# Eight PSUM banks for the first unit of a hybrid decoder layer, and two token tiles issued behind landed ones

**Profile.** The page is one execution under the profiler, slowest core; times in us unless marked ns, Lnnn a source line. Parts: engine busy times, 40 slices in busy tenths (PEclk is TensorE's granted clock), DMA queues, the critical chain, the costliest instruction groups (busy, mean ns, idle before and its releaser), DMA issues.

```text
span 2358.6 us, 40842 instructions; the slowest of 8 cores (2353.2 to 2358.6 us)
## 1 busy us (share of the span) xinstructions
PE 2203.2 (93%) x15452; PEld 1461.5 (62%) x15452; DVE 789.5 (33%) x1762; ACT 528.6 (22%) x1214; POOL 200.9 (9%) x190
## 2 busy tenths in 40 slices
PE   3789999998999999989999979999999999999993
PEld 2566666665666666656666646666666666666662
DVE  3644545555434323412223441121113111311155
ACT  3323343434535534211111211000100001001031
POOL 0000000000000010211110000010001000100100
PEclk9999999999999999989999989999999999999997
DMA  9547646586455556978878537566756675766466
GB/s 228 158 60 133 116 122 109 131 118 140 87 74 99 88 70 95 136 96 77 81 79 125 66 46 75 66 80 79 79 60 85 71 77 64 91 77 74 57 73 145
DMA packets 393918, 223.38 MB, mean 95 GB/s; under 512 B 139872, under 2 KB 389232, under 8 KB 391408
## 3 DMA queue, kind: packets, MB, share of 16 engines
q0 software_dynamic: 328624, 132.21, 51.4%
q1 hardware_dynamic: 65104, 88.56, 12.8%
HBM read 317.69 MB, written 35.26 MB: 150 GB/s over the span
## 4 chain that ended last, share of the span: by engine, by line
PE 86%; DVE 5%; DMA 5%; issue 2%; ACT 2%; DVEq 0%; SPq 0%; ACTq 0%; POOL 0%; POOLq 0%
PE ps L538 51%; PE ps L732 17%; PE ps L561 7%; PE ps L723 5%; DVE arena L1291 2%; DMA arena<-w_bup 2%; DMA rs<-arena 1%; PE ps L661 1%; PE ps L671 1%; DMA arena<-xp 1%; DMA arena<-w_in 1%; DMA arena<-sr 1%; DVE arena L1036 1%; DVE arena L1026 0%; DVE arena L1240 0%
## 5 line engine op out<-in xcount | busy, mean ns | idle before, releaser
L538 PE MATMUL ps<-arena 128*128 128x346 bf16 (+2 forms) x8144 | 1256.4, 314 | 0.0
L538 PEld LDWEIGHTS ps<-arena 128*128 128x128 bf16 x8144 | 791.1, 98 | 427.3 <-issue 10.0
L732 PE MATMUL ps<-arena 128*128 128x346 bf16 (+1 forms) x2880 | 427.9, 312 | 5.6 <-DVE arena L1313 3.9
L732 PEld LDWEIGHTS ps<-arena 128*128 128x128 bf16 x2880 | 282.0, 98 | 152.1 <-issue 8.4
L561 PE MATMUL ps<-arena 128*128 128x256 bf16 (+1 forms) x2176 | 266.9, 278 | 3.4 <-DVE arena L1036 3.0
L1313 DVE TENSOR_TENSOR arena<-arena,ps 128x348 bf16<-128x348 f32 x132 | 68.1, 516 | 546.2 <-PE ps L538 546.2
L1004 ACT ACTIVATE arena<-ps 128x348 f32<-128x348 f32 x132 | 60.8, 461 | 790.7 <-PE ps L538 790.7
L561 PEld LDWEIGHTS ps<-arena 128*128 128x128 bf16 (+1 forms) x2176 | 207.3, 99 | 48.1 <-issue 21.4
L1273 DVE TENSOR_TENSOR arena<-arena,ps 128x346 f32<-128x346 f32 (+1 forms) x240 | 123.9, 516 | 266.6 <-PE ps L732 266.6
L723 PE MATMUL ps<-arena 128*128 128x346 bf16 (+1 forms) x768 | 121.2, 314 | 13.2 <-DMA arena<-w_bup 11.6
L1265 DVE TENSOR_TENSOR arena<-ps,arena 128x346 f32<-128x346 f32 (+1 forms) x96 | 49.9, 520 | 218.1 <-PE ps L723 214.7
(11 more groups left out here) (110 smaller groups left out, 1270.0 us busy)
## 6 DMA issues: line engine op xcount, KB each, us to landing
arena<-w_in POOLq DMA_DIRECT2D x24, 1024.0 KB, 14.0
arena<-w_fd POOLq DMA_DIRECT2D x32, 704.0 KB, 8.6
arena<-w_in POOLq DMA_DIRECT2D x40, 512.0 KB, 10.5
arena<-w_fg POOLq DMA_DIRECT2D x20, 1024.0 KB, 13.7
arena<-w_fu POOLq DMA_DIRECT2D x20, 1024.0 KB, 16.6
arena<-sr SPq DMA_DIRECT2D x64, 256.0 KB, 3.0
rs<-arena SPq DMA_DIRECT2D x64, 256.0 KB, 3.2
arena<-xoT SPq DMA_DIRECT2D x4, 2080.0 KB, 21.0
```

Source lines behind the costliest of these rows:

```text
L538: ins = pe.matmul(o, lhsT=wv[:, kt, c0:c0 + m], rhs=h[:, kt, :], start=kt == 0, stop=kt == KT - 1)
L732: ins = pe.matmul(o, lhsT=wv[:, kt, (nt % 2) * 128:(nt % 2) * 128 + 128], rhs=MT[:, kt, t0:t1], start=kt == 0, stop=kt == nk - 1)
```

**Old kernel.**

| what | value |
|---|---|
| time, median of three | 2362.32 us |
| profiled execution: its time, its span on the slowest core | 2360.11 us, 2358.6 us |
| spans of the eight cores | 2353.2 to 2358.6 us |
| PE (TensorE matmul) busy | 2203.2 us, 93% |
| DVE (VectorE) busy | 789.5 us, 33% |
| ACT (ScalarE) busy | 528.6 us, 22% |
| POOL (GpSimd) busy | 200.9 us, 9% |
| PE busy in 40 to 60, 80 to 100, 120 to 140 us | 14.40, 16.52, 14.43 us of 20 |
| DMA share in 20 to 40, 100 to 120 us | 1.04, 0.34 |

**Computes.**

```
h = rmsnorm(x, norm_mix)
proj = h @ w_in                       # q, k, v, gates of both branches: 11,280 columns
y_a = (rmsnorm(o_a)   * silu(g_a)) @ w_gla_up     # branch A, 4 heads of 128 x 256
y_b = (layernorm(o_b) * silu(g_b)) @ w_ret_up     # branch B, 4 heads of 256 x 256, rotary
x = x + (sigmoid(gate_a) * y_a + sigmoid(gate_b) * y_b) @ w_out
x = x + swiglu(rmsnorm(x, norm_ffn))
return rmsnorm(x, norm_final)         # and the branches' states
```

**Change tried.** The first unit's groups (N, V, K, Q, and all of GD) take their banks from all eight in turn. Before the steps of the first unit, TensorE waits until each of these groups has been evicted. The loads of tiles 2 and 3 (the third and fourth) wait until the tile ahead has landed, and the cosine table of the preceding tokens (`csp`) is issued behind tile 3 where it was issued behind tile 2.

```diff
@@ tables()
     for it in ITEMS:
+
+        some = eight if it[0] in ("V", "K", "Q") and it[1] == 0 else three
         if it[0] == "N":
             for g in range(4):
-                group(("N", it[1], g), three)
+                group(("N", it[1], g), eight)
         elif it[0] == "GD":
-            group(it, three, ("GD",))
+            group(it, eight, ("GD",))
         elif it[0] == "E":
             group(it, three)
         elif it[0] in ("V", "G"):
-            group(it, three, it[:2])
+            group(it, some, it[:2])
         elif it[0] in ("K", "Q"):
-            group(it, three, it[:2] if UNITS[it[1]][0] else ("QK", it[1]))
+            group(it, some, it[:2] if UNITS[it[1]][0] else ("QK", it[1]))
@@ step(it) on TensorE
             if kind == "kst":
+                if k == 0:
+                    for x in dense_of(0):
+                        if x[0] == "N":
+                            for g in range(4):
+                                emptied_of(("N", x[1], g))
+                        elif x[0] != "X":
+                            emptied_of(x)
@@ token loads on SP
             w.wait_ge(xn_ready, i - 2)
             if i == 1:
                 w.wait_ge(ring_in[st.slot[("V", 0)]], 16)
+            elif i in (2, 3):
+                w.wait_ge(x_in[i - 1], 16)
             src = xp[t0:t1, :] if i < 8 else xo[t0 - T_PRE:t1 - T_PRE, :]
             sp.dma_start(out=XT[i % 3][0:t1 - t0, :], in_=src).then_inc(x_in[i % 3], 16)
-            if i == 2:
+            if i == 3:
                 sp.dma_start(out=CSP, in_=csp).then_inc(csp_in, 16)
```

**Outcome.** The edit saved 0.62% of the run time.

The changed kernel takes 2346.2 us (median of four runs, 2344.86 to 2349.87) where the kernel before, run beside it, takes 2361.2 us (2359.24 to 2362.73): a ratio of 0.9938 with a 95% interval of 0.9909 to 0.9967, about 15 us less.

The account below looks back on a forecast made before the run. The prediction took TensorE's waits for tiles to be transposed, normalised and evicted to bound the first unit, with TensorE nearly always busy afterwards. It summed 2362.3 - 12 (banks) + 3 (loads) = 2353.3 us, predicting 2353.5 us, range 2345 to 2361.

Parts of the forecast that it names:

- What bounds the first unit: First unit, about 150 of 2,360 us: TensorE waits for tiles transposed, normalised and evicted; its gain should reach the end.
- The banks' size: First unit: eight banks remove at most 17.6 us of TensorE's bank waits, part returning as row waits; near 12 us net.
- all that lies ahead of the keys of tile 8: First unit before tile 8's key products: about 1.5 us gained from the banks.
- tile 12's transposes: Transposes between third block's key products and next token product: 3.4 us, about 1.2 needed, so 2.2 us go; likewise tile 15.
- tiles 10 and 11: First unit, tiles 10 and 11: eight banks gain 1 us at each.
- tile 16: First unit, tile 16: eight banks gain 1 us.
- the keys of tile 8: First unit, after tile 8's key products: eight banks gain about 3 us.
- the sum: Whole kernel: 2362.3 us less 12 for the banks plus 3 for the loads, giving 2353.3 us.
- The loads: Token loads at the start: staggering returns nothing and costs about 3 us, by added latency and the fifth tile queuing behind the table.
- The way to slower: Tiles take 7 us each, fourth near 42, fifth near 50; banks only turn waits into row waits: 2368 us; slower: 0.08.

**Why the prediction was right, and where its sizes were off.**

The prediction was 2353.5 us, from 2345 to 2361, and 2346.2 us were measured. The main cause of the gain is that TensorE no longer waits for a PSUM bank in the first unit. With eight banks alone, and the token loads as before, the kernel took 2341.3 and 2340.7 us beside 2357.2 us of the kernel before on the same chip, as large a gain as that of the whole change (2346.2 beside 2361.2 us). From the first key product to the first recurrence step it took 112.0 us with eight banks, 124.9 us with three (125.4 us with three on the chip of the other two) and 121.3 us with four. In that stretch, as means over the eight cores:

| us | three banks (before) | four banks | eight banks alone | whole change |
|---|---|---|---|---|
| length | 124.9 | 121.3 | 112.0 | 111.9 |
| TensorE busy | 106.1 | 104.8 | 101.7 | 101.6 |
| TensorE waits for an eviction | 16.5 | 12.3 | 0.7 | 0.7 |
| TensorE waits for a tile's normalised rows | 2.2 | 3.9 | 9.6 | 9.6 |

**What bounds the first unit.** The prediction said that TensorE waits there for banks, and that what the first unit gains reaches the end, since from the second unit on TensorE is nearly always busy. Right: the first step came 10.3 us earlier on average with the whole change, the last up-projection 12.1 us, the end 14.1 us. Of the 3.8 us added behind the first step, 1.5 lie in the last stores (22.6 us from the last product to the end before, 21.1 after); the rest is open, as the stages between, from the first step to the end of the last up-projection, take 1062.5 to 1066.5 us in the eight traces.

The Trainium skill says in "Perfetto Trace Analysis", section "Matmuls" of "Optimizing Tensor Performance", that independent matmul groups should rotate through different PSUM banks, so that the eviction of one overlaps the next one's products. This case's traces agree, with the 16.5 us of waits that became 0.7. They add that with four banks for chains of six groups (two key products, four transposes) TensorE still waits 12.3 us.

**The banks' size.** The prediction had at most 17.6 us of waits removed, part of it returned as waits for normalised rows, and near 12 us net. The mechanism is as forecast, and the net was under-sized: 14.4 us until the first step (176.6 us to 162.2 us with eight banks alone), and 16 to 17 us in the time. For all that lies ahead of the keys of tile 8 the prediction had 1.5 us; so much was gained before the first key product alone (51.7 us to 50.2). Place by place on core 1 of the whole change, from the start of one token product to the next, the gaps shrank by 2.7 us at tile 12's transposes and 1.9 at tile 15's where 2.2 was said (0.8 at tile 15 with eight banks alone, where the token product ahead of it took 3.62 us in place of 2.76), by 2.2 and 1.0 us at tiles 10 and 11 where 1 was said, and by 0.6 at tile 16 where 1 was said. From the keys of tile 8 to the next token product it is 3.4 us, where 3 was said. A gain of 2.7 us at tile 13 was not counted, and 2.5 us came back at tile 14, in a wait of 3.3 us for its rows. What the sum left out is the 4.4 us of busy time in the table: after the keys of tile 11 the 16 transposes were three pieces of 0.61, 0.38 and 0.38 us, and in one run they are 1.06 us, 0.3 us less. That the restarts make up all of the 4.4 us is argued and not shown. The clock is not the reason: cores with a mean granted clock of 0.97 in the stretch have 105.6 to 106.0 us of busy time before, and 100.8 and 101.1 us with eight banks alone.

**The loads.** The prediction said that the staggered loads return nothing and cost about 3 us, since each issued tile adds its latency and the fifth tile queues behind the cosine table. Right up to the first step. The first key product came 2.7 us later than before with the whole change and 2.6 us later with the loads alone, whose first step was 3.1 us late. A tile issued behind a landed one came in about 5.6 us after it (third tile at 32.3 us after the second at 26.7, means over the cores), where tiles in flight together came 4.0 us apart (31.0 after 27.0). The fifth tile came at 45.5 us instead of 42.2. With the waits on landed tiles taken out and the table left behind the fourth tile, the fifth came at 42.0 us and the first key product at 50.2: the staggering is the cost, and the table's place alone is harmless. Whether the fifth tile loses more behind a late table, as the prediction had it, was not run apart.

The steps that did not hold are two sizes of the sum: the banks' 12 us, and the 3 us of the loads carried to the end whole. Eight banks alone gained 16 us on one chip (2341.3 and 2340.7 us beside 2357.2) and 17 us on another (2340.6 beside 2357.5). The loads alone, with three banks, lost nothing at the end: 0.9994 of before (0.9983 to 1.0005). With eight banks it is open: on one chip the whole change took 2343.3 us and eight banks alone 2340.6, with executions of the two that overlap. One place where the lateness goes is seen: the staggering often sets the two cores 2n and 2n+1 of a pair 7 to 13 us apart, and the later core's last stores then go faster, with 14.7 us from the last matrix product to the end beside 19.8 us on the earlier core. So the sum was -12 + 3 where about -16 to -17 and between 0 and +3 were measured. Its 9 us compare with 15 us measured, and the 2346.2 us lie inside the range, near its lower end.

**The way to slower** was that the loads' latency is handed on tile by tile until the banks' gain only turns into waits for normalised rows. The traces show that wait growing, from 2.2 to 9.6 us behind the first key product, but by less than half of the 15.8 us of waits for banks that went. The fourth and fifth tile came at 38.2 and 45.5 us, as means over the cores, where that way had them near 42 and 50; a tile issued behind a landed one came in 5.6 us after it, where it had 7.

**What to carry to other kernels.**

Count the PSUM groups that TensorE can finish before the evicting engine has come round: here two key products and four transposes behind them, so three or four banks stall each round, and the idle banks of a later stage can be lent to this one at the price of one wait before that stage, in which the traces show no idle time of TensorE here. Take as the gain not the waits for banks but what is left when the evicting engine's own queue is the next limit: 15.8 us of waits went, and 7.4 us came back. Holding a load back until the one ahead has landed does not make that one land much sooner (26.7 us beside 27.0 us); it adds a latency per load (a tile 5.6 us after the one ahead, where it was 4.0). Moving a load that is wanted later, here the cosine table, one place back cost nothing (first key product at 50.2 us either way).

**What the runs showed of the hardware.**

Two cores' stores to memory slow each other when they come together. With the loads alone, core 0 stored at about 200 GB/s while core 1 was storing and at about 360 GB/s from the moment it was done. On another chip, from the last matrix product to the end it is 18.0 to 21.0 us with eight banks alone, where the two of a pair come within 6 us, and 14.8 to 16.1 us for the later one in the whole change, where staggered loads set the two 7 us or more apart. Being late at the start is then partly free, and a mean over cores or a time of the slowest core hides it.

The Trainium skill says in "HBM Reference", section "Specifications (TRN2)", that the two cores of a memory domain share its bandwidth, about 425 GB/s for one core alone and about 358 GB/s each when both stream. The traces agree that there is sharing, between cores 2n and 2n+1. They differ in size, for these stores: about 360 GB/s alone and about 200 GB/s each together.

A wait can cost TensorE more than its length. Behind a wait of 3.3 us for a tile's rows the same 16 transposes took 1.86 us at a granted clock of 0.50 (1.2 GHz) on one core and 1.05 us at 1.00 (2.4 GHz) on another, and the token product after them 3.62 and 1.91 us.
